# Splitting the attention's gate weight tiles on ScalarE and VectorE instead of GpSimd, with eight half-tile buffers

## The edit

GpSimd's loop is taken out. ScalarE makes the high part of tile t (two copies of 128x512, `gate_tile_high(t)`) and VectorE the rest (two subtractions, `gate_tile_low(t)`), each at a fixed place of its program, in order; TensorE waits once per tile. There are eight half buffers, in four pairs A to D, dealt out by `HIGH_AT`; pair C includes the one over `ctok`. Pair C is first used by tile 2, whose high part stands in ScalarE's program before the copy of `kcm` out of PSUM. Of the 40 products of the tiles after `mga1`, 16 instead of 20 now stand in the first half of the sample attention and 24 instead of 20 in the second, and none between its two transposed batches.

```diff
+HIGH_AT = "ABCADBCDCDCD"
         half_high = [part(*at, 512).rearrange("p (k c) -> p k c", k=4) for at in (
-            (work_r, 7048), (work_r, 7560), (work_r, 8072), (work_r, 8584), (act_r, 6640), (act_r, 7152), (work_r, 6280))]
+            (work_r, 7048), (work_r, 7560), (work_r, 8072), (work_r, 8584), (work_r, 6280), (act_r, 13568), (act_r, 6640),
+            (act_r, 7152))]
         def high_half(n):
-            return half_high[n if n < 4 else 4 + (n - 4) % 3]
+            return half_high[2 * "ABCD".index(HIGH_AT[n // 2]) + n % 2]
...
@@ TensorE
-                    if kk == 0 or k == first:
-                        pe.wait_ge(half_low, 2 * len(GATE_TILES) * L + half + 1)
+                    if k == first:
+                        pe.wait_ge(half_low, len(GATE_TILES) * L + n + 1)
...
-                    at = 20 * hb
-                    merge_products(at, 15 if hb == 0 else 11)
+                    merge_products(16 * hb, 15)
                     sample_turned(n)
-                    merge_products(at + 15 - 4 * hb, 4)
                     sample_turned(n + 1)
+                    merge_products(16 * hb + 15, 1)
                     sample_values(n, hb, 0)
-                    merge_products(at + 19 - 4 * hb, 1)
                     sample_values(n + 1, hb, 1)
                     if hb:
-                        merge_products(36, 4)
+                        merge_products(32, 8)
                         sample_rows_turned(1)
@@ ScalarE
+                def gate_tile_high(t):
+                    b, own = GATE_TILES[t], HIGH_AT[:t].rfind(HIGH_AT[t])
+                    sc.wait_ge(*landed_at("w_hg" if b[0] == "h" else f"mg{int(b[3]) // 2}", l))
+                    if own >= 0:
+                        sc.wait_ge(*MM[L].filled(GATE_TILES[own]))
+                    for n in (2 * t, 2 * t + 1):
+                        last = A(high_half(n), gate_half(n, ring), ACT.Copy)
+                    last.then_inc(gate_high, 1)
+
+                sc.wait_ge(h_ready[L], KD)
+                gate_tile_high(0)
+                gate_tile_high(1)
                 take(AXR[L], "hidk")
...
+                sc.wait_ge(kv_stored[L], 16 * 6)
+                gate_tile_high(2)
                 bank = take(AXR[L], "kcm")
                 A(kraw.rearrange("p s n -> p (s n)"), bank[:, 0:NCS * NCB], ACT.Copy).then_inc(*st.up(kraw_ready))
...
+                gate_tile_high(3)
+                sc.wait_ge(*AXR[L].filled("krt3"))
+                gate_tile_high(4)
...
                 out_gate(1)
+                gate_tile_high(5)
                 turned(0)
                 unit_exp(1)
+                gate_tile_high(6)
                 unit_exp(2)
...
@@ VectorE
+                def gate_tile_low(t):
+                    ve.wait_ge(gate_high, len(GATE_TILES) * L + t + 1)
+                    for n in (2 * t, 2 * t + 1):
+                        last = V.tensor_tensor(gate_half(n, ring_r), gate_half(n, ring), high_half(n).bitcast(F32),
+                                               ALU.subtract)
+                    last.then_inc(half_low, 1)
...
                 compressed_scale()
+                gate_tile_low(3)
                 unit_reduce(1)
                 unit_turned(0)
+                gate_tile_low(4)
...
                     sample_reduce(n + 1)
+                    if hb == 0:
+                        gate_tile_low(8)
                     sample_scale(n, 0)
...
                     sample_row(n + 1, 1)
+                    if hb == 0:
+                        gate_tile_low(9)
+                        gate_tile_low(10)
+                    else:
+                        gate_tile_low(11)
@@ GpSimd
-                def high_of_gates(n):
...
-                po.wait_ge(h_ready[L], KD)
-                for n in range(2 * len(GATE_TILES)):
-                    high_of_gates(n)
-                    low_of_gates(n)
+                po.wait_ge(*MM[L].filled("mga3"))
                 values_by_sequence(0)
```

More of the change, by code:

```diff
@@ L442, in hybrid_step @@
         gates_in = sem("prompt_gates_in_order")
-        n_lo, half_low, half_used = sem("normalised_low"), sem("gate_half_low"), sem("gate_first_half_used")
+        gate_high = sem("gate_tile_high")
+        n_lo, half_low = sem("normalised_low"), sem("gate_tile_low")
         mm_full, mm_act, mm_dve = lsem("mm_full"), lsem("mm_emptied_by_act"), lsem("mm_emptied_by_dve")
@@ L800, in gate_tile @@
                                           n_high[k], h_low[:, k, :], k == 0, k == KD - 1)
-                    if k == 3:
-                        last.then_inc(half_used, 1)
                 if end == KD:
@@ L1542, in layer @@
                 merge_gate(0, 0)
+                gate_tile_high(7)
                 unit_exp(3)
@@ L1550, in layer @@
                         turned(3)
+                        gate_tile_high(8)
                     def sample_exp(n):
@@ L1583, in layer @@
                         merge_gate(1, 1)
+                        gate_tile_high(9)
+                        gate_tile_high(10)
                     else:
+                        gate_tile_high(11)
                         for m, y in GATES[2:]:
@@ L2023, in layer @@
                                     ALU.subtract).then_inc(n_lo, 1)
+                def gate_tile_low(t):
[4 more added lines that the diff above has]
+                    last.then_inc(half_low, 1)
+                gate_tile_low(0)
+                gate_tile_low(1)
                 gates_by_row()
+                gate_tile_low(2)
                 ve.wait_ge(kraw_ready, L + 1)
@@ L2048, in layer @@
                 unit_turned(1)
+                gate_tile_low(5)
                 unit_scale(2)
@@ L2053, in layer @@
                 unit_turned(2)
+                gate_tile_low(6)
                 unit_reduce(3)
@@ L2086, in layer @@
                         unit_out(3)
+                        gate_tile_low(7)
                     def sample_reduce(n):
```

## The program it belongs to

```
for l in range(2):
  h = rmsnorm(x);  P = h @ w_in[l]         # q/f/i, keys and values, gates
  a = HGRN2(h)                             # out-gate: hg (4 tiles of 128 columns)
  b = NSA(h)                               # compressed, selected and window attention
  x += (sigmoid(g_a) * (a @ W_a) + sigmoid(g_b) * (b @ W_b)) @ w_out[l]
  x += W_down(gelu(causal_conv3(h2 @ W_gate)) * (h2 @ W_up)),  h2 = rmsnorm(x)
y = rmsnorm(x)        # new keys and values, states and conv rows are outputs too
```

## Baseline

| | |
|---|---|
| time, median of 3 runs (lowest to highest) | 1133.88 us (1131.43 to 1134.0) |
| profiled execution: its own time, its span | 1128.56 us, 1126.8 us |
| TensorE busy | 1091.3 us (97%) |
| VectorE busy | 746.3 us (66%) |
| ScalarE busy | 523.9 us (46%) |
| GpSimd busy | 296.4 us (26%) |
| chain that ended last | TensorE 86%, VectorE 9%, ScalarE 2% |
| VectorE subtraction of 128x2048 (another stage), mean | 2221 ns |

### Its profile

One profiled execution on the slowest core, in us unless ns is written; L12 is line 12 of the kernel. 1 busy time (PEld: TensorE's weight loads), 2 busy tenths in 40 slices (PEclk: granted clock), 3 DMA queues, 4 the chain that ended last, 5 costly groups with the idle time before them and its releaser, 6 DMA issues.

```text
span 1126.8 us, 21196 instructions
## 1 busy us (share of the span) xinstructions
PE 1091.3 (97%) x8565; PEld 1019.1 (90%) x8565; DVE 746.3 (66%) x1313; ACT 523.9 (46%) x853; POOL 296.4 (26%) x394
## 2 busy tenths in 40 slices
PE   6999999899999999999999999999999999999997
PEld 5998777779999999999999878777899999999996
DVE  5697575757567777763478874666756677777443
ACT  4542364543355555542454435645335655555232
POOL 2156654422120111100023584542312111110002
PEclk8999999999999999999999999999999999999999
DMA  9564441348644444335455635214784444432321
GB/s 294 134 196 176 133 130 47 113 123 248 221 148 143 151 149 147 113 139 168 150 120 186 201 119 163 76 47 132 222 267 149 144 149 149 152 130 101 133 80 47
DMA packets 152391, 165.98 MB, mean 147 GB/s; under 512 B 32236, under 2 KB 115046, under 8 KB 152038
## 3 DMA queue, kind: packets, MB, share of 16 engines
q1 hardware_dynamic: 152294, 164.63, 46.8%
HBM read 156.16 MB, written 12.46 MB: 150 GB/s over the span
## 4 chain that ended last, share of the span: by engine, by line
PE 86%; DVE 9%; ACT 2%; issue 1%; DMA 1%; SPq 0%; DVEq 0%; ACTq 0%
PE mm L719 60%; PE ax L719 22%; PE ax L722 4%; ACT attb L1349 1%; DVE ring_low L1717 1%; DVE attb L1875 1%; DMA ring<-in_state_conv 1%; DVE attb L2112 1%; DVE mixb L2080 0%; DVE wt L2108 0%; DVE h_low L1711 0%; DVE sm L2105 0%; ACT work_parts L1349 0%; DVE attb L2111 0%; DVE sm L1825 0%
## 5 line engine op out<-in xcount | busy, mean ns | idle before, releaser
L1717 DVE TENSOR_TENSOR ring_low<-ring,work_parts 128x2048 fp32r<-128x2048 f32 (+2 forms) x116 | 257.5, 2221 | 132.3 <-ACT work_parts L1349 131.9
L719 PE MATMUL mm<-h_low,work_parts 128*128 128x320 f32 x1104 | 343.7, 311 | 0.0
L719 PE MATMUL mm<-work_parts 128*128 128x320 f32 (+1 forms) x960 | 303.7, 316 | 8.2 <-DVE h_low L1711 4.1
L1349 ACT ACTIVATE work_parts<-ring 128x2048 fp32r<-128x2048 f32 (+2 forms) x116 | 211.7, 1827 | 153.1 <-PE mm L719 82.8
L719 PE MATMUL mm<-work_parts,ring_low 128*128 128x320 f32 x896 | 275.9, 308 | 0.0
L719 PEld LDWEIGHTS mm<-h_low,work_parts 128*128 128x128 f32 x1104 | 207.9, 188 | 0.3
L719 PE MATMUL mm<-act_parts,ring_low 128*128 128x320 f32 x624 | 192.6, 309 | 0.0
L719 PEld LDWEIGHTS mm<-work_parts 128*128 128x128 f32 x960 | 180.5, 188 | 12.3 <-issue 4.6
L719 PE MATMUL mm<-act_parts,work_parts 128*128 128x320 f32 x688 | 183.3, 312 | 0.0
L719 PEld LDWEIGHTS mm<-work_parts,ring_low 128*128 128x128 f32 x896 | 168.8, 188 | 0.0
L719 PE MATMUL ax<-act_parts,work_parts 128*128 128x320 f32 x544 | 126.2, 310 | 0.6 <-DVE ring L2158 0.6
(11 more groups left out here) (254 smaller groups left out, 1717.5 us busy)
## 6 DMA issues: line engine op xcount, KB each, us to landing
ring<-in_w_gate_up SPq DMA_DIRECT2D x44, 1024.0 KB, 6.5
ring<-in_w_in SPq DMA_DIRECT2D x10, 2048.0 KB, 9.2
ring<-in_w_in SPq DMA_DIRECT2D x18, 1024.0 KB, 5.6
ring<-in_w_down SPq DMA_DIRECT2D x8, 1536.0 KB, 6.7
ring<-in_w_out SPq DMA_DIRECT2D x4, 2048.0 KB, 13.9
ring<-in_w_down SPq DMA_DIRECT2D x4, 2048.0 KB, 8.0
ring<-in_w_in SPq DMA_DIRECT2D x32, 128.0 KB, 3.8
ring<-in_cache_cmp_kv SPq DMA_DIRECT2D x32, 128.0 KB
```

The costliest lines, as they stand in the source:

```text
L719: return nc.tensor.matmul(out, lhsT, rhs, start=start, stop=stop)
L1349: return nc.scalar.activation(out, in_, f, **kw)
L1717: V.tensor_tensor(unit_of(u, ring_r), unit_of(u, ring), unit_high(u).bitcast(F32), ALU.subtract).then_inc(*st.up(w_low[l]))
```

## Measured

The edit cost 1.2% of the run time.

The changed kernel takes 1145.82 us (median of 4 runs, 1141.23 to 1152.14), the kernel before 1133.06 us in the same comparison (1131.43 to 1134.0). The ratio is 1.0121 with a 95% interval of 1.0084 to 1.0159: slower by about 13 us. The profiled execution took 1144.36 us, with a span of 1142.6 us against 1126.8 us.

A forecast was written before the change was run, and what follows sets the result against it. TensorE was taken to bound the attention stage, losing each microsecond it waits for the softmax chains. Store wait 15 us plus late low parts 6 us less closed waits 9.4 us: about 11 to 12 us slower, 1145 us, range 1138 to 1151 us.

The forecast's parts named there:

- the wait for the stores of the new keys and values: ScalarE, before copying the compressed keys: TensorE's transposes held about 8 us in layer two, 7 us in layer one, 15 us.
- The late low parts: VectorE's low parts of tiles 9, 10 and 11 in the attention: new waits, about 3 us a layer, 6 us together.
- The closed waits: Attention stage: TensorE's waits of 1.42 and 2.38 us and smaller ones close, giving back 4.7 us a layer, 9.4 us.
- The reason given: VectorE stands still while GpSimd subtracts: the scaling of 128x256 takes 1.40 us beside a subtraction, 0.34 us without.
- The verdict: Whole kernel: slower by over 0.3%, given a chance of 0.88.

## Looking back

### Why the prediction was right

The forecast was 1145 us, and 1145.82 us was measured. Point by point:

- **The main cause is the wait for the stores of the new keys and values, which now stands in ScalarE's program ahead of the copy of the compressed keys.** The prediction put it at 8 us in the second layer and 7 us in the first, from the time at which GpSimd got past the same wait before. Measured were 7.87 and 6.34 us of TensorE idle time, 14.2 us. With the wait and tile 2's parts moved behind the next transposes the wait was gone from TensorE's timeline and the kernel took 1135.2 us instead of 1145.8 us; with nothing but this wait added, the kernel before took 1153.5 us instead of 1133.1 us.
- **The half clock behind that wait was not in the sum.** By the end of the wait the granted clock had fallen to 0.50, and it stayed there for about 10 us of work in each layer: twelve transposes took 2.8 us instead of 1.5 us, 48 small matmuls 5.5 us instead of 3.3 us. The page TensorE: Matmul & The Clock Gate of the Trainium skill, section HAM oscillation, describes such a clock, which falls while TensorE waits for a DMA, so that the work that follows starts slow; the trace agrees. VectorE takes its maxima from these matmuls and had them 9.2 us after the transposes began, instead of 6.0 us. From there on the softmax chain took as long as before, so the stretch up to the first transposed probabilities grew by that much, from 15.2 to 18.3 us. The half clock costs about 3.1 us in each layer there, 6.2 us in all. Another 1.4 us went to a short half-clock stretch late in the second layer.
- **The low part of tile 3, ahead of the next maxima, was not in the sum either, and cost nothing net.** It takes about 1.2 us in VectorE's program, and two small steps just ahead of it became 1.2 us shorter without GpSimd beside them (0.17 and 0.41 us instead of 1.04 and 0.75 us).
- **The late low parts were sized right as waits:** about 3 us a layer were forecast, 1.34 and 1.64 us measured in the first layer. They were 6.0 us in both layers. What they cost may be more: with the late low parts moved as well as the store wait, the kernel took 1127.1 us, against 1135.2 us with the store wait alone moved, and the granted clock rose. The likely rest of those 8.1 us is the half clock behind them, which the profile with the store wait alone moved shows behind both waits of the first layer. That is not shown to be the cause, since the clock fell near the same place without a wait as well.
- **The closed waits were sized right:** 9.4 us were forecast; 8.0 us of waits behind the scaling of the sample attention and 1.1 of the 1.5 us behind that of the prompt's went, 9.1 us. The reason given holds: the scaling of 128x256 took 1.40 us beside a GpSimd subtraction and takes 0.34 us now. The page SBUF — State Buffer of the Trainium skill, section SBUF: two separate sides, says that VectorE, in the operations that need the pair of ports that it shares with GpSimd, and GpSimd hold this pair one at a time, each for a whole instruction, while the other waits; these durations agree (the GpSimd subtraction took 1.27 us).

The mechanism was right, and that the number came out within 1 us is in part luck. The terms that were forecast, 15 + 6 - 9.4 us, measured 14.2 + 6.0 - 9.1 us, 11.1 us in all. The half clock adds 7.6 us to that. Against it stand 0.9 us won ahead of the first layer's stage and about 2 us of small gains in the stage that no single wait shows. Together that is the 15.8 us between the two profiled executions, 4 us more than the sum. The medians differ by only 12.8 us, because the kernel before was faster in its profiled execution (1128.56 us) than it usually is: its median lies 4.5 us above that one, the changed kernel's only 1.5 us above its own. The verdict did not hang on the omitted terms, since the store wait alone is larger than all gains together.

### What to carry to other kernels

Work that is moved into another engine's in-order program takes its waits along: before placing it, look up when each of those waits ended in the old trace, and what stands behind the new place. Here GpSimd could sit out a wait for stores at no cost, and the same wait in ScalarE's program held TensorE for 14 us; a few lines further down it still cost 1.2 to 1.8 us a layer, by holding back ScalarE's exponentials. The same holds for the consumer: a part that is made after the last short step, with TensorE next in line, is a wait in full length, and moved ahead of that step it disappears.

Taking a loop off GpSimd can be worth it where VectorE's steps are what TensorE waits for, even when VectorE gets part of the work: its busy time rose by only 3 us for 48 subtractions, and with both placements mended the change gave 5.1 us (1127.1 against 1132.2 us).

### What the runs showed of the hardware that was not expected

- A wait can cost more than its length. After 6.3 and 7.9 us of idle TensorE the granted clock was at 0.50 for about 10 us of work. With the store wait alone put into the kernel before it was at 0.50 for 12 us after 5.4 us of idle time in the second layer, but for only about 3 us after 5.7 us in the first. That line added 11.1 us of waits and 20.4 us to the time.
- After waits of only 1.3 to 1.6 us the clock fell to 0.50 at some places of one profile, and stayed at 1.00 at the same places of another. It also fell without a wait: in the fastest kernel it was 0.57 from 218 to 222 us, behind 56 small matmuls, with no wait in the 12 us ahead. What the clock follows besides idle time was not settled here.
- The time of a kernel spreads with its clock. The 13 runs of the kernel before in the first comparison go from 1127.68 us at a mean granted clock of 0.992 to 1135.53 us at 0.982, a spread of 0.7%.
- Filling most of a wait with matmuls that nobody needs kept the clock in one layer and not in the other, where 1.90 us of waiting remained, and the kernel was no faster for it (1150.5 us, against 1145.8 us without them).
- The six stores of a layer (three of 256 KB and three of 64 KB) are seen as landed 5.4 to 5.5 us after SyncE begins to issue them (692.52 to 697.9 us after the change, 686.61 to 692.15 us before it), most of which, 3.7 us, is SyncE issuing six of them one after another.
